# Dealing a layer's projections over 15 slots instead of 12 rounds, with another order of attention, output projection and weights

**Profiler page.** The page is one execution under the profiler, slowest core; times in us unless marked ns, Lnnn a source line. Parts: engine busy times, 40 slices in busy tenths (PEclk is TensorE's granted clock), DMA queues, the critical chain, the costliest instruction groups (busy, mean ns, idle before and its releaser), DMA issues.

```text
span 340.0 us, 7064 instructions; the slowest of 8 cores (332.1 to 340.0 us)
## 1 busy us (share of the span) xinstructions
PE 281.6 (83%) x1726; PEld 134.3 (39%) x1726; DVE 200.2 (59%) x589; ACT 170.5 (50%) x329; POOL 185.2 (54%) x202
## 2 busy tenths in 40 slices
PE   0765897595649999999999999999999796978655
PEld 0512445241215445444545453544545332324321
DVE  1632774766338485858577685948585552627341
ACT  3430155536335658575666666665655744343520
POOL 2436574184684757483847557575737546263620
PEclk9999999896969999999999999999999967679987
DMA  6999829578997766677847475765627324040231
GB/s 187 272 333 338 254 91 292 176 133 280 278 240 229 176 144 176 156 199 127 227 116 218 126 201 120 227 96 159 145 61 145 90 87 134 22 151 36 62 94 64
DMA packets 64103, 56.61 MB, mean 167 GB/s; under 512 B 45408, under 2 KB 46528, under 8 KB 64064
## 3 DMA queue, kind: packets, MB, share of 16 engines
q1 hardware_dynamic: 64064, 56.16, 61.6%
HBM read 37.14 MB, written 8.39 MB: 134 GB/s over the span
## 4 chain that ended last, share of the span: by engine, by line
PE 51%; DVE 18%; DMA 10%; issue 10%; ACT 4%; POOL 3%; SPq 2%; DVEq 1%; POOLq 0%; ACTq 0%
PE p_b L413 37%; PE p_b L586 8%; DMA s_st<-w_in 4%; DMA s_st<-w_out 4%; PE p_b L491 2%; DVE s_ys L894 2%; DVE s_bst L883 2%; DVE s_par L865 2%; DVE s_xr L924 2%; DVE s_ssq L826 2%; DMA s_xs<-x 2%; DVE s_qkn L836 2%; DVE s_mixed L917 1%; ACT s_xn L654 1%; PE p_b L518 1%
## 5 line engine op out<-in xcount | busy, mean ns | idle before, releaser
L413 PE MATMUL p_b<-s_w_in_bf,s_xT 128*128 128x512 bf16 (+1 forms) x768 | 183.5, 389 | 18.1 <-DVE s_t L813 6.5
L413 PEld LDWEIGHTS p_b<-s_w_in_bf,s_xT 128*128 128x128 bf16 x768 | 73.8, 103 | 99.8 <-issue 47.1
L586 PE MATMUL p_b<-s_w_out_bf,s_mT 128*128 128x512 bf16 x256 | 60.8, 392 | 3.7 <-DMA s_mT<-s_mixed 3.7
L1092 POOL TENSOR_TENSOR s_mixed<-s_ys,s_gates 128x512 bf16<-128x512 f32 x16 | 20.3, 1267 | 63.3 <-ACT s_gates L721 63.3
L735 ACT ACTIVATE s_Pff<-p_b,s_mtmp 128x512 f32<-128x512 f32 x62 | 40.9, 685 | 26.1 <-POOL s_Pbf L1083 26.0
L1083 POOL TENSOR_TENSOR s_Pbf<-s_Pff,s_EBc 128x512 bf16<-128x512 f32 x32 | 39.9, 1268 | 24.1 <-ACT s_Pff L735 24.1
L586 PEld LDWEIGHTS p_b<-s_w_out_bf,s_mT 128*128 128x128 bf16 x256 | 25.5, 100 | 36.4 <-issue 8.3
L1083 POOL TENSOR_TENSOR s_Pbf<-s_Pff,s_EBp 128x512 bf16<-128x512 f32 x30 | 37.5, 1272 | 0.0
L735 ACT ACT_TABLE_LOAD x15 | 19.2, 1283 | 33.8 <-PE p_b L491 33.8
L851 DVE TENSOR_TENSOR s_sT<-p_b,s_par 128x256 bf16<-128x256 f32 x32 | 12.1, 419 | 40.5 <-PE p_b L518 40.5
L1061 POOL TENSOR_SCALAR s_xn<-s_xs,s_ss 128x1024 bf16<-128x1024 f32 x16 | 18.9, 1182 | 21.4 <-ACT s_ss L662 21.4
(11 more groups left out here) (93 smaller groups left out, 337.2 us busy)
## 6 DMA issues: line engine op xcount, KB each, us to landing
s_xs<-x SPq DMA_DIRECT2D x16, 512.0 KB, 5.2
s_xr<-x SPq DMA_DIRECT2D x16, 512.0 KB, 5.4
out<-s_xr SPq DMA_DIRECT2D x32, 256.0 KB, 2.3
s_st<-w_in SPq DMA_DIRECT2D x14, 512.0 KB, 9.6
s_rt<-rope SPq DMA_DIRECT2D x16, 256.0 KB, 5.3
s_st<-w_out SPq DMA_DIRECT2D x6, 512.0 KB, 12.5
s_xr<-w_in SPq DMA_DIRECT2D x5, 512.0 KB, 15.5
s_xr<-w_out SPq DMA_DIRECT2D x2, 512.0 KB, 11.2
```

What stands on the lines that cost most here:

```text
L413: ins = pe.matmul(out[:, 0:n], xT[t % NXT][:, c, :], w_in_bf[:, c, c0:c0 + n], start=c == 0, stop=c == 7)
L586: ins = pe.matmul(B_O[hf][:, :], mT[t % 2][:, c, :], w_out_bf[:, c, hf * 512:(hf + 1) * 512], start=c == 0, stop=c == 7)
L1092: pool.tensor_tensor(mixed[:, 0:512], ybuf, gate_r, ALU.mult).then_inc(g_mr, 1)
```

**Starting point.**

- median of 3 runs: 339.87 us (338.65 to 340.26)
- profiled execution: 341.53 us
- span of its slowest core: 340.0 us
- TensorE matmul busy: 281.6 us (83%)
- VectorE, ScalarE, GpSimd busy: 200.2, 170.5, 185.2 us
- mean granted TensorE clock of that core: 0.933
- bytes moved by DMA: 56.61 MB

**Task.**

```python
h = rms_norm(x, norm_w)                        # x: (8, 2048, 1024)
proj = einsum('bsd,de->bse', h, w_in)          # 1024 -> 2816
rq, rk, rv, rg, sq, sk, sv, sg = split(proj)   # 256 256 512 512 512 128 128 512
rq, rk = rotary(rq), rotary(rk)
ro = retention(rq, rk, rv)                     # 4 heads, chunks of 128, decaying state
ro = group_norm(ro) * ret_norm_w * silu(rg)
so = sliding_window_attention(sq, sk, sv, q_norm_w, k_norm_w, sinks, rel_bias)  # 8 heads, 2 kv heads, window 128
so = so * silu(sg)
out = x + einsum('bse,ed->bsd', concatenate([ro, so]), w_out)   # 1024 -> 1024
```

**Modification.** The 48 projections of tiles 4 to 15 become units in a fixed order (`UNITS`) and are dealt out over slots 0 to 14 (`slot_units`), at most four a slot; every engine's program asks `unit_at(t, place)` what it has to do at each of four places of slot t. Attention of tile t stands ahead of the output projection of tile t - 1. `Pf` has four buffers. The first weights are those of the sliding-window q and k/v; ScalarE rounds half of each piece, and VectorE or GpSimd the other half; the casts of w_out move from slot 0 to slots 0 and 1. PSUM banks are shared out anew: the output projection shares its banks with the gates, and scores share theirs with attention. The normalisation of q and k is split in two. An `Exp` of one element follows the gates in each slot on ScalarE. Stores are issued a slot later.

```diff
+W_FRONT = [(0, C_SQ, 512, c, 2) for c in (0, 2, 4, 6)] + [(0, C_SKV, 256, c, 4) for c in (0, 4)]
+W_FRONT += [(0, c0, 512, c, 2) for c0 in (C_QK, C_V) for c in (0, 2, 4, 6)]
...
+    other = ["dve"] * 4 + ["pool"] * 2 + ["pool"] * 4 + ["dve"] * 4
+    other += ["pool"] * 4 + ["pool", "pool", "dve", "dve"] + ["dve", "dve", "pool", "pool"] * 2
+    return [["act"] * (p[4] // 2) + [e] * (p[4] // 2) for p, e in zip(PIECES, other)]
...
+UNITS = [(kind, f) for f in range(LEAD, NT) for kind in ("qk", "v", "sq", "skv")]
+def slot_units():
+    work = {"qk": 2, "v": 2, "sq": 2, "skv": 1}
+    early, total = UNITS[:-2], sum(work[kind] for kind, _ in UNITS[:-2])
+    slots, done, t = [[] for _ in range(NT)], 0, 0
+    for unit in early:
+        while t < NT - 3 and (len(slots[t]) == 4 or done * (NT - 2) >= (t + 1) * total):
+            t += 1
+        slots[t].append(unit)
+        done += work[unit[0]]
+    slots[NT - 2] = UNITS[-2:]
+    return slots
...
-        Pf = [Pff[:, 0:512], Pff[:, 512:1024]]
+        Pf = [Pff[:, 0:512], Pff[:, 512:1024], st[3][:, 0:512], st[3][:, 512:1024]]
...
-        B_SC, B_SP, B_PS = [bank[6], bank[4]], [bank[5], bank[7]], [bank[6], bank[4]]
-        B_KV, B_PR, B_O, B_PV = bank[5], bank[4], [bank[7], bank[6]], [bank[5], bank[7]]
+        B_SC, B_PS, B_PV = [bank[4], bank[6]], [bank[4], bank[6]], [bank[4], bank[6]]
+        B_SP, B_KV, B_PR, B_O = [bank[5], bank[7]], bank[5], bank[7], [bank[2], bank[3]]
...
             def scores_cur(t):
...
-                if t > 0:
-                    pe.wait_ge(v_y, t)
-                if t > 1:
-                    pe.wait_ge(v_ot, 2 * t - 2)
+                if t > 0:
+                    pe.wait_ge(v_ms, 2 * t)
...
             for t in range(NT):
-                f = t + LEAD
-                if f < NT:
-                    proj_qk(f)
+                proj_unit(t, 0)
                 scores_cur(t)
-                if f < NT:
-                    proj_v(f)
+                proj_unit(t, 1)
                 if t > 0:
                     scores_prev(t)
                 proj_rg(t)
                 ret_scores(t)
-                if f < NT:
-                    proj_sq(f)
+                proj_unit(t, 2)
                 if t + 1 < NT:
                     ret_state(t)
                 ret_out(t)
-                if f < NT:
-                    proj_skv(f)
+                proj_unit(t, 3)
                 proj_sg(t)
-                if t > 0:
-                    out_proj(t - 1, 0)
-                    out_proj(t - 1, 1)
+                if t == 0:
+                    transpose_x(LEAD + 1)
                 attend(t)
+                if t > 0:
+                    out_part(t - 1, 0, 0, 8)
+                    out_part(t - 1, 1, 0, 8)
...
             def exps(t, which):
-                    if n > 1:
-                        act.wait_ge(g_p, n - 1)
-                    act.activation(Pf[n % 2], ...
+                    if n > 3:
+                        act.wait_ge(g_p, n - 3)
+                    act.activation(Pf[n % 4], ...
...
                 gate_ret(t)
                 gate_swa(t)
+                act.activation(warm[:, :], eps5[:, :], AF.Exp)
...
             (VectorE, end of the slot)
                 denominators(t, 0)
                 denominators(t, 1)
+                if 0 < t < NT - 1:
+                    residual(t - 1, 0)
                 mix_swa(t, 0)
                 mix_swa(t, 1)
```

More of the change, by code:

```diff
@@ L40, with casters, casts_done @@
 N_FRONT = len(W_FRONT)
-LATE_SLOTS = (0, 1, 2, 3, 5, 6)
+LATE_SLOTS = (4, 5, 6, 0, 1, 2, 4, 5, 6, 0, 1, 2, 6, 0, 1, 2)
+def casters():
+    other = ["dve"] * 4 + ["pool"] * 2 + ["pool"] * 4 + ["dve"] * 4
+    other += ["pool"] * 4 + ["pool", "pool", "dve", "dve"] + ["dve", "dve", "pool", "pool"] * 2
+    return [["act"] * (p[4] // 2) + [e] * (p[4] // 2) for p, e in zip(PIECES, other)]
+CASTERS = casters()
 def piece_slot(n):
-    return n % 10 if n < N_FRONT else LATE_SLOTS[(n - N_FRONT) % 6]
+    return n % 10 if n < N_FRONT else LATE_SLOTS[n - N_FRONT]
 def slot_turn(n):
     return sum(piece_slot(m) == piece_slot(n) for m in range(n + 1))
-def casts_done(n):
-    return sum(p[4] // 2 for p in PIECES[:n + 1])
+def casts_done(engine, n, k=3):
+    return sum(c.count(engine) for c in CASTERS[:n]) + CASTERS[n][:k + 1].count(engine)
 def pieces_of(matrix, c0):
@@ L278, in load_xr @@
                     last = max(n for n in range(len(PIECES)) if piece_slot(n) == 4 + t)
-                    sp.wait_ge(v_cast, casts_done(last))
-                    sp.wait_ge(g_cast, casts_done(last))
+                    wait_cast(sp, last, 0)
+                    wait_cast(sp, last, PIECES[last][4] - 1)
                 else:
@@ L289, in load_rot, with load_piece @@
                 sp.dma_start(out=rt[t % 4][:, :], in_=rope_d[t * 128:(t + 1) * 128, :]).then_inc(drt[t % 4], 16)
+            def load_piece(n):
+                matrix, c0, cols, first, chunks = PIECES[n]
+                before = [m for m in range(n) if piece_slot(m) == piece_slot(n)]
+                if before:
+                    m = before[-1]
+                    wait_cast(sp, m, PIECES[m][4] // 2 - 1)
+                    wait_cast(sp, m, PIECES[m][4] - 1)
+                src = (wout_d if matrix else win_d).rearrange("(c p) n -> p c n", p=128)
+                sp.dma_start(out=wslot[piece_slot(n)][:, :].rearrange("p (c n) -> p c n", c=chunks),
+                             in_=src[:, first:first + chunks, c0:c0 + cols]).then_inc(dw[piece_slot(n)], 16)
             def load_w(matrix, c0):
                 for n in pieces_of(matrix, c0):
[L293 to L300, removed]
+                    load_piece(n)
             def store(t, hf):
@@ L341, in sp_program @@
             load_x(1)
-            load_w(0, C_QK)
[L343 to L347, removed]
+            sq, out1 = pieces_of(0, C_SQ), pieces_of(1, 512)
+            load_piece(sq[0])
+            load_piece(sq[1])
+            load_x(2)
+            load_piece(sq[2])
+            load_piece(sq[3])
+            load_x(3)
+            load_w(0, C_SKV)
+            load_rot(0)
+            load_rot(1)
+            load_w(0, C_QK)
             load_rot(2)
             load_rot(3)
-            load_w(0, C_SQ)
-            load_w(0, C_SKV)
+            load_w(0, C_V)
             load_x(4)
-            load_rot(4)
             load_w(0, C_RG)
@@ L370, in sp_program @@
                     load_rot(t + 6)
+                turn_unit(t, 0)
+                turn_unit(t, 1)
+                for kind, f in SLOT_UNITS[t]:
+                    if kind == "qk" and f + 2 < NT:
+                        turn_x(f + 2)
+                if t == 0:
+                    for n in out1:
+                        load_piece(n)
                 if t + 1 < NT:
                     load_xr(t + 1)
-                if f < NT:
-                    turn_qk(f)
-                if f + 2 < NT:
-                    turn_x(f + 2)
-                if t > 0:
-                    store(t - 1, 0)
+                turn_unit(t, 2)
                 turn_ret(t)
-                if f < NT:
-                    turn_qn(f)
-                if t > 0:
-                    store(t - 1, 1)
             turn_swa(NT - 1)
-            store(NT - 1, 0)
-            store(NT - 1, 1)
+            for t in range(NT - 2, NT):
+                store(t, 0)
+                store(t, 1)
             for i in range(2 * NXR):
@@ L417, in proj_qk @@
             def proj_qk(f):
+                if f < LEAD:
+                    pe.wait_ge(v_kn, 2 * f + 2)
+                    pe.wait_ge(a_vx, f + 1)
+                if f == LEAD:
+                    pe.wait_ge(a_vb, 1)
                 if f > LEAD:
@@ L455, in proj_skv, with proj_unit @@
                 project(f, b_skv(f), C_SKV, 256, p_skv)
+            def proj_unit(t, place):
+                kind, f = unit_at(t, place)
+                if kind == "qk":
+                    proj_qk(f)
+                if kind == "v":
+                    proj_v(f)
+                if kind == "sq":
+                    proj_sq(f)
+                if kind == "skv":
+                    proj_skv(f)
             def proj_rg(t):
                 if t == 0:
-                    pe.wait_ge(a_qnT, 1)
-                if t > 0:
-                    pe.wait_ge(a_gr, t)
+                    pe.wait_ge(a_vb, 3)
+                if t == 1:
+                    pe.wait_ge(v_xT, 2 * LEAD + 4)
+                if t > 1:
+                    pe.wait_ge(v_ot, 2 * t - 3)
                 project(t, B_RG, C_RG, 512, p_rg)
@@ L564, in attend, with out_part @@
                     ins.then_inc(p_pv, 1)
[L566 to L572, removed]
-                if hf == 1 and t + 1 == NT:
-                    pe.wait_ge(v_ot, 2 * t)
-                for c in range(8):
+            def out_part(t, hf, c0, c1):
+                if c0 == 0 and hf == 0 and t + 1 < NT:
+                    pe.wait_ge(a_gr, t + 2)
+                if c0 == 0 and hf == 1 and t + 1 < NT:
```

(359 more changed lines are left out.)

272 lines of the change are left out of this document (122 added, 150 removed).

**Forecast.** TensorE was taken to bound the kernel where it is fed, 105 to 265 us; gains could come only from the stretches around it. 13 us idle, 8 us clock and 5 us early sum to 26: 339.9 - 26 = 314 us, likely 302 to 329.

**Outcome.** The kernel now needs 11.9% more time.

The changed kernel takes 380.59 us (379.86 to 381.31, 4 runs) against 340.06 us (338.65 to 340.37) of the kernel before: the ratio is 1.119 (1.115 to 1.123), some 40 us slower. The profiled executions span 378.6 and 340.0 us.

What follows compares the result with a forecast made beforehand.

Steps and rivals of the forecast that it cites:

- 13 us of idle time: From 265 to 340 us: projections in all slots but the last win back some 13 of 21 us of TensorE idle time.
- 8 us of clock: In the stretches 60 to 105 and 265 to 340 us: about 8 of the 16 us of slower matmuls come back.
- the early stretch: From 60 to 105 us: moving casts of w_out to slot 1, shared with ScalarE, gains 5 us.
- the middle: From 105 to 265 us: TensorE busy 157.6 of 160 us at full clock; only less matmul work could shorten it.
- The slower case: Every slot: scores waiting for the mixed tile make slots chain-bound at 17.5 us or more, about 345 us; chance of slower 0.09.

**Why the prediction was wrong.**

**The main cause of the slowdown.** The change puts the output projection into the two PSUM banks (buffers into which TensorE writes) of the gate projections. The output projection of tile t - 1 must then wait until ScalarE has read both gates of tile t, and ScalarE reads them last in its slot, behind the retention output's statistics, the group norm's two small activations and a table load of 1.28 us. The order of TensorE's program is fixed, so it stands still at that point in every slot: 43.1 + 6.1 us before the output projection in the profile of the changed kernel. With only the output projection's banks changed, and the waits that go with them, the kernel took 341.1 us instead of 380.6; with the shared banks alone put into the kernel before, that one rose from 338.8 to 418.4 us.

**It is the late reader more than the sharing by itself.** With the banks still shared, but the gates ahead of the group norm on ScalarE and the normalisation behind the mixed tile on VectorE and GpSimd, the kernel took 336.6 us, with 16.1 us of gate waits left, 9.8 us of them in slot 1. It takes both moves. The gates alone gave 383.2 us: the wait at the output projection fell to 15.7 us, but the group norm was now late, VectorE's mixed tile stood behind it, and the scores, which share banks with attention, waited 35.9 us for it. The normalisation alone gave 382.9 us, with 47.6 us of gate waits.

**Where the prediction failed.** It reckoned that the last rounds would give back 13 us of idle time and 8 us of clock, and the early stretch 5 us, 26 us together, and that the middle, where TensorE was busy 157.6 of 160 us, would stay as it was: 314 us, where 380.6 us were measured. The step that failed is the one on the middle: it took a full TensorE as a property of the stretch, put the new bank table at nothing, and counted the output projection's move behind attention as a gain. In a round of the kernel before, the output projection began 4.4 us before the end of the gate that would have freed its new bank, at 220.05 us:

```profile
215.68 3.62 PE L586 MATMUL p_b<-s_w_out_bf,s_mT 128*128 128x512 bf16 x16
...
218.16 1.28 ACT L721 ACT_TABLE_LOAD   x1
219.45 0.60 ACT L721 ACTIVATE s_gates<-p_b 128x512 f32<-128x512 f32 x1
```

This stood in the trace, and the new wait stood in the program. An estimate from that round: 4.4 us, less the 0.7 us that attention would now cover, is 3.7 us in each of 15 slots, or some 55 us; 49.2 us were measured.

**The slower case was half seen.** The prediction's way to a slower kernel was a slot bound by a chain, at 17.5 us or more, with 345 us as its price. The slots did become chain-bound: the gates of two neighbouring slots start at 242.13 and 259.53 us, 17.4 us apart, and over 15 slots (82.0 to 363.5 us) the mean is 18.8 us; before it was 16.2 us (81.2 to 323.9 us). But the chain named was scores waiting for the mixed tile, and in the changed kernel that wait is 1.2 us. The chain that closed the slot went through the gates. The price was short as well: 15 x 17.5 us on top of 82 us is the gate of the last slot, and the ending behind that gate, 16.1 us in the kernel before, was left out; with it such slots come to about 361 us.

**The clock came on top.** The two kernels with the normalisation moved differ only in the group norm's place on ScalarE, and both have complete records. TensorE is busy 289.0 us with the late gates and 274.0 us with the early ones on the same matmuls: 15 of the 45 us between them are slower matmuls. The output projection's took 469 ns in the mean with the long gate waits and 397 ns without. The granted clock from 130 to 370 us of the changed kernel was 0.92, where the kernel before had 1.00 from 105 to 265 us. Not every gap cost clock: in two neighbouring slots of the changed kernel the 16 matmuls of the output projection took 3.61 us at a granted clock of 1.00 behind a gap of 2.62 us, and 6.23 us at 0.56 behind one of 3.7 us. The Trainium skill (TensorE: Matmul & The Clock Gate, Part 1) says that the clock has two states, 1.2 and 2.4 GHz, and that activity releases the lower one. The traces agree: output projection matmuls of one shape take 376 to 379 ns where the granted clock is 1.00, and behind the 10.1 us wait for the gate in slot 1 they take 631 ns at first and 379 ns at the end.

**The early stretch.** The prediction counted 5 us of gain there, from the casts of w_out taken out of the first slot; the stretch lost instead. The first output projection began at 110.3 us, before at 105.9, and TensorE's idle time up to it rose from 35.0 to about 43.8 us. In slot 1 ScalarE, which now rounds half of each piece, waited 6.2 us for a piece of w_out, with the gates behind it. With other banks for the output projection it still started only at 109.4 us, after 9.1 us of waiting for the transposed mixed tile, whose transposes were issued from 99.8 us on, behind three loads of w_out and one of x. No run was made on this; it is read from the traces.

**What was right, and what fell short even without the wait.** Dealing out the projections did fill the end, but by less than forecast, and the early stretch gave nothing. In the run of 336.6 us the last 75 us hold 59.9 us of matmuls at a clock of 0.98, where the kernel before had 53.9 us at 0.81. Its windows, and behind them the early one of the kernel before (time, then busy us of TensorE, of its weight loads, of VectorE, ScalarE and GpSimd, then granted clock and DMA):

```profile
0.00:111.00 111.00, 71.70 (x486) 36.07 (x487) 47.57 (x129) 64.87 (x139) 43.44 (x61) 0.87 0.78 227
111.00:335.40 224.40, 202.27 (x1250) 95.81 (x1248) 138.12 (x444) 131.30 (x272) 127.33 (x127) 0.99 0.58 139
260.40:335.40 75.00, 59.94 (x371) 27.85 (x369) 41.40 (x141) 36.05 (x67) 34.71 (x36) 0.98 0.38 100
...
0.00:105.87 105.87, 70.86 (x465) 35.27 (x466) 56.03 (x143) 40.77 (x92) 55.96 (x73) 0.92 0.83 234
```

Faster matmuls gave back 7.6 us (TensorE busy 274.0 against 281.6 us), close to the 8 us forecast. The idle time of the last 75 us fell from 21.1 to 15.1 us: 6 us, where 13 were forecast. In the early stretch, up to the first output projection, it rose from 35.0 to 39.3 us, where 5 us of gain were forecast, and in the middle from 2.4 to 7.1 us. So this kernel's span is 4.6 us shorter and not 26 us, and with other banks the change came to 341.1 us: the terms for idle time were too large even with the bank wait out of the way.

**What to carry to other kernels.**

When a change lets two results share a PSUM bank, find the last reader of the first, look up in the trace when it ends, and compare that with the time at which the second is to begin: the difference, less what the engine can do meanwhile, is what TensorE can lose in every round. A stretch in which TensorE is full says what can't be gained there, not what can't be lost. When a chain is shortened at one end, look for a second way from the same late result to the bottleneck engine; here the group norm reached TensorE through the gates and through the mixed tile, and only both moves together paid.

**What the runs showed of the hardware.**

Gaps cost clock beside the idle time: with gate waits of 1.3 to 4.0 us a slot and one of 9.8 us, 47.6 us in all instead of 16.1 us, the same matmuls took 15.0 us longer beside 30.1 us more idle time. A switch of ScalarE's table from Exp to Silu took about 1.3 us from the end of the last Exp at 240.82 us to the start of the Silu at 242.13 us. The Trainium skill (ScalarE: Activation LUTs, What ACT_TABLE_LOAD costs) gives about 1283 ns for the load and, with a drain, 2.66 us for the switch; the load agrees with 1283 ns in all 16 slots, but no drain is seen here, and for this switch the measured 1.3 us stands.
